# Homes of gathered rows and of weight tiles moved to byte addresses that are multiples of 512

## Chip, cores and metric

The kernel runs on one core of a Trainium2 chip. The metric is the device time of one execution in microseconds (us). The engines are TensorE (PE, with its weight loads as PEld), VectorE (DVE), ScalarE (ACT), GpSimd (POOL) and SyncE (SP). A core has 16 DMA engines, which all queues share.

## What is computed

One layer of a decoder, on 1024 prompt rows and 8 sample rows of 1024 float32 values. A mixer (projection, gated convolution, chunked spatial gating, output projection) is followed by a retrieval network, which is nearly all of the time:

```python
def peer_block(xb, w_q, sub_keys, expert_u, expert_v):
    q = jnp.einsum('td,de->te', xb, w_q).reshape(tb, PEER_HEADS, 2, D_HALF)
    s = jnp.einsum('thpc,hpkc->thpk', q, sub_keys)
    sv, si = lax.top_k(s, PEER_TOPK)
    cand = sv[:, :, 0, :, None] + sv[:, :, 1, None, :]
    cv, ci = lax.top_k(cand.reshape(tb, PEER_HEADS, 256), PEER_TOPK)
    ...
    expert = (i1 * N_KEYS + i2).reshape(tb, PEER_HEADS * PEER_TOPK)
    g = jax.nn.softmax(cv, axis=-1)
    act = jax.nn.gelu(jnp.einsum('tkd,td->tk', expert_u[expert], xb))
    return jnp.einsum('tk,tkd->td', g * act, expert_v[expert])
```

Each of the 1032 rows picks 128 of 16,384 experts (8 heads of 16), and reads a row of 4096 bytes from `expert_u` and one from `expert_v` for each of them: 1.08 GB of the 1.2 GB that the kernel moves.

## The kernel before

All buffers in the on-chip memory (SBUF, 128 partitions) are placed one behind the other, in the order in which `nc.sbuf_tensor` names them, each with a size that is rounded to 32 bytes per partition. So a buffer's address is what lies ahead of it in bytes, and nothing in the code asks for an alignment.

**Opening** (`begin`, to about 190 us): conditioning vectors, the mixer for the first 256 rows and the sample rows. Its own buffers, `mod` and `s_x` among them, lie in a stretch that the main part uses again.

**Main part** (`mix_and_peer`): 32 rounds. A round handles 32 of the 128 picks of each row in a block of 128 rows; four rounds make a block. POOL's instruction stream sets the order of the gathers. `gather_u` (L1323) fetches 128 rows of `expert_u`, one per partition, into one of `URING = 6` homes `u_rows`: four of them (`spare`) lie in the last fifth of the large tensor `wide`, two are tensors of their own. VectorE multiplies a home with the block's inputs `ps_x` and sums (`product`, L1810), and the home is free again (`dots_done`). `gather_v` (L1335) fetches 128 rows of `expert_v`, for 32 of the block's rows with four picks each, into one of `RING = 8` homes in `v_all`; TensorE sums them into `ps_y` in groups of four homes (`quad`, L2113), with weights from `spread`. From the second round on the two kinds alternate, so a round has 64 gathers, and there are 2064 in all with 16 for the sample rows.

Beside the gathers the mixer goes on for the other 768 rows, to about 1790 us: SP loads weight tiles of 512 KB through `w_ring` (two homes, L1222, 84 tiles), TensorE projects (L1923).

**The search** for the picks of one head (`retrieve_keys`, `retrieve_pairs`) runs on VectorE between the products. It takes the eight largest of 128 scores, writes the scores without them to `s_less` (L1725), takes the next eight from there, forms 256 sums in `cand`, and does the same with `cand_less` (L1751). The two parts of a head follow each other, some products apart, and no head begins before the one ahead has ended.

**The addresses**, by the sizes of the tensors in their order (bytes per partition from the start of SBUF):

| home | what lands there | before | remainder by 512 | after | remainder by 512 |
|---|---|---|---|---|---|
| `wide` (with 4 of 6 `u_rows`) | w_in, w_q, u rows | 25216 | 128 | 25600 | 0 |
| `v_all` | w_ada, w_out, v rows | 111232 | 128 | 111616 | 0 |
| `w_ring0`, `w_ring1` | weight tiles | 179584, 183680 | 384 | 180224, 184320 | 0 |
| `u_rows5` | u rows | 193952 | 416 | 188416 | 0 |
| `u_rows4` | u rows | 198048 | 416 | 192512 | 0 |
| `hT`, `yT`, `x1_in`, `out_rows`, `gate_b`, `h2_in` | rows of 4 KB | | 128 | | 0 |

The rows of the expert tables start at multiples of 4096 bytes within their tables, before and after. The two homes in `yT` that the last gathers use are in the table's last line.

Of the kernel before, what the change touches and what calls it, by code (L numbers as in the profile page):

```python
# [6 lines left out]
F32 = mybir.dt.float32  # L7
# [7 lines left out]
P = 128  # L15
D = 1024
# [8 lines left out]
KEYS = 128  # L25
# [38 lines left out]
def build(nc, t):  # L64
    scratch = {
        "mod": nc.dram_tensor("mod_rows", (9, 6, D), F32, kind="Internal").ap(),
        "x1": nc.dram_tensor("x1_rows", (NBLK * P, D), F32, kind="Internal").ap(),
        "h2": nc.dram_tensor("h2_rows", (NBLK * P, D), F32, kind="Internal").ap(),
    }
    with ExitStack() as ctx:  # L70
        ident = ctx.enter_context(nc.sbuf_tensor("ident", [P, P], F32))
        keysT = ctx.enter_context(nc.sbuf_tensor("keysT", [P, HEADS * 2, KEYS], F32))

        wide = ctx.enter_context(nc.sbuf_tensor("wide", [P, KD * IN_DIM], F32))
        slots = [wide[:, s * KD * CONV:(s + 1) * KD * CONV].rearrange("p (k n) -> p k n", k=KD) for s in range(5)]
        w_in = dict(zip("vchbu", slots))
        w_q = slots[0:4]
        gate2_w = [wide[:, a:a + 2 * D].rearrange("p (k n) -> p k n", k=2)
                   for s in (4, 2) for a in (s * KD * CONV, s * KD * CONV + 2 * D)]
        spare = [wide[:, a:a + D] for a in range(4 * KD * CONV, 5 * KD * CONV, D)]  # L80
        h2_in = ctx.enter_context(nc.sbuf_tensor("h2_in", [P, D], F32))
        v_all = ctx.enter_context(nc.sbuf_tensor("v_all", [P, KD * D], F32))
        w_out = v_all[:, :].rearrange("p (k n) -> p k n", k=KD)
        wsT = ctx.enter_context(nc.sbuf_tensor("wsT", [P, G, P], F32))
        hold = {
            "ident": ident, "keysT": keysT, "w_in": w_in, "w_out": w_out, "w_q": w_q, "v_all": v_all, "wsT": wsT,
            "h2_in": h2_in, "gate2_w": gate2_w, "wide": wide,
            "hT": ctx.enter_context(nc.sbuf_tensor("hT", [P, KD, PASS], F32)),
            "yT": ctx.enter_context(nc.sbuf_tensor("yT", [P, KD, PASS], F32)),
            "x_rows": [ctx.enter_context(nc.sbuf_tensor(name, [P, D], F32)) for name in ("x1_in", "out_rows")],  # L90
            "gate1_b": ctx.enter_context(nc.sbuf_tensor("gate_b", [P, D], F32)),
            "feature": ctx.enter_context(nc.sbuf_tensor("feature", [P, 5, KD], F32)),
            "gain_f": ctx.enter_context(nc.sbuf_tensor("gain_f", [P, G], F32)),
            "conv_f": ctx.enter_context(nc.sbuf_tensor("conv_w_f", [P, CB, 3], F32)),
            "bs_b": ctx.enter_context(nc.sbuf_tensor("bs_b", [P, G, P], F32)),
            "tail": ctx.enter_context(nc.sbuf_tensor("tail", [P, CB, 2], F32)),
            "r1": ctx.enter_context(nc.sbuf_tensor("r1", [P, NBLK - 1], F32)),
            "y_junk": ctx.enter_context(nc.sbuf_tensor("y_junk", [P, D], BF16)),
            "eps": ctx.enter_context(nc.sbuf_tensor("p_eps", [P, 1], F32)),
            "zero": ctx.enter_context(nc.sbuf_tensor("zero_f", [P, 1], F32)),  # L100
            "one": ctx.enter_context(nc.sbuf_tensor("one", [P, 1], F32)),
            "warm": ctx.enter_context(nc.sbuf_tensor("warm", [P, 1], F32)),
            "count_i": ctx.enter_context(nc.sbuf_tensor("count_i", [P, TOPK], mybir.dt.int32)),
            "zeros": ctx.enter_context(nc.sbuf_tensor("zeros", [P, P], BF16)),
            "ps_m": ctx.enter_context(nc.psum_tensor("ps_m", [P, D], F32)),
        }
        held = {
            "wq_landed": [ctx.enter_context(nc.semaphore(f"wq_landed{i}")) for i in range(4)],
            "x_landed": [ctx.enter_context(nc.semaphore(f"x_landed{j}")) for j in range(2)],
            **{name: ctx.enter_context(nc.semaphore(name)) for name in (*EVERY_PASS, *ACROSS)},  # L110
        }
        opening = begin(nc, t, scratch, hold, held, ctx)
        main = mix_and_peer(nc, t, scratch, hold, held, spare, ctx)
        block = ctx.enter_context(nc.Block())

        @block.sync
        def _(sp):
            opening["sync"](sp)
            main["sync"](sp)

        @block.gpsimd
        def _(pool):
            main["constants"](pool)
            opening["gpsimd"](pool)
            main["gpsimd"](pool)

        @block.scalar
        def _(act):
            main["scalar"](act, opening["scalar"](act))

        @block.tensor
        def _(pe):
            main["tensor"](pe, opening["tensor"](pe))

        @block.vector
        def _(dve):
            main["vector"](dve, opening["vector"](dve))
# [804 lines left out]
def mix_and_peer(nc, t, scratch, hold, held, spare, outer):  # L942
# [4 lines left out]
    URING = 6  # L947
# [23 lines left out]
    out_rows_done, h2_first, ada_done, ada_added, mod_stored, gate2_stored, stored = [held[n] for n in ACROSS[:7]]  # L971
# [15 lines left out]
    def sb(name, shape, dt=F32):  # L987
        return outer.enter_context(nc.sbuf_tensor(name, shape, dt))
# [2 lines left out]
        return outer.enter_context(nc.semaphore(name))  # L991

    w_ring = [sb(f"w_ring{i}", [P, KD // 2, 2 * P]) for i in range(2)]
    dev_z = sb("dev_z", [P, 2 * (2 + PASS)])
    v_dev = dev_z[:, 0:2 * PASS].rearrange("p (g b c) -> p g b c", g=2, b=2)
    v_norm = sb("v_norm", [P, 2, 2, P])
# [2 lines left out]
    z = dev_z[:, :].rearrange("p (i n) -> p i n", i=2)  # L999
    shift1_f, scale1_f, gate1_f, shift2_f, scale2_f = [feature[:, n, :] for n in range(5)]  # L1000

    u_rows = spare + [sb(f"u_rows{s}", [P, D]) for s in range(URING - 1, len(spare) - 1, -1)][::-1]
    h2T_main = sb("h2T", [P, KD, P])
    v_rows = [v_all[:, s * D:(s + 1) * D] for s in range(RING)]

    q_sb = sb("q_sb", [P, QCOLS])
    qT_sb = sb("qT_sb", [P, QCOLS])
    s_sb = sb("s_sb", [P, 2, KEYS])
    s_less = sb("s_less", [P, 2, KEYS])
    top_v = sb("top_v", [P, 2, TOPK])  # L1010
    top_i = sb("top_i", [P, 2, TOPK], U32)
    top_f = sb("top_f", [P, 2, TOPK])
    cand = sb("cand", [P, TOPK, TOPK])
    cand_less = sb("cand_less", [P, CAND])
    pair_v = sb("pair_v", [P, TOPK])
    pair_i = sb("pair_i", [P, TOPK], U32)
    pair_hl = sb("pair_hl", [P, 2, TOPK], U32)
# [295 lines left out]
    def gpsimd(pool):  # L1313
# [2 lines left out]

        def gather_u(g, idx):

            if g >= WIDE * ROUNDS + URING:
                pool.wait_ge(sample_dots, g - WIDE * ROUNDS - URING + 1)  # L1320
            elif g >= URING:
                pool.wait_ge(dots_done, g - URING + 1)
            pool.indirect_dma_start(u_rows[g % URING][:, :], None, t["expert_u"][0],  # L1323
                                    bass.IndirectOffsetOnAxis(ap=idx, axis=0)).then_inc(u_landed[g % URING], 16)
# [19 lines left out]
        for n in range(ROUNDS + 1):  # L1344
            if n == 6 * (PASSES - 1) + 1:
                pool.wait_ge(o_done, KD // 2 * (PASSES - 1))
                pool.memset(spread_s, 0.0).then_inc(spread_zeroed, 1)
            for i in range(WIDE):
                if n == 0 and i in (16, 20, 24, 27):
                    if i == 16:  # L1350
                        pool.wait_ge(v_idx_ready, 1)
                    gather_first(2 * (16, 20, 24, 27).index(i))
                if n < ROUNDS:
                    if n == 0 and i == 0:
                        pool.wait_ge(u_half_ready, n + 1)
                    if i == (TOPK if n == 0 else 0):
                        pool.wait_ge(u_idx_ready, n + 1)
                    gather_u(WIDE * n + i, u_idx[n % KEPT][:, i:i + 1])
                elif i < NS:
                    if i == 0:  # L1360
                        pool.wait_ge(s_idx_ready, 4)
                    gather_u(WIDE * n + i, s_idx[:, i // 2, i % 2:i % 2 + 1])
                if n >= 2 or n == 1 and i >= RING:
                    if i == 0:
                        pool.wait_ge(v_idx_ready, n)
                    m = tile_at(i)
                    g = TILES * (n - 1) + i
                    gather_v(g if n < ROUNDS or i < TILES // 2 else g + NS, v_idx[(n - 1) % KEPT][:, m:m + 1])
                    if n == ROUNDS and i == TILES // 2 - 1:
                        for e in range(NS):  # L1370
                            gather_v(g + 1 + e, s_idx[:, e // 2, e % 2:e % 2 + 1])
# [846 lines left out]
```

## Time and profile before

| | us |
|---|---|
| median of 3 runs | 3072.79 |
| lowest, highest | 3072.71, 3074.43 |
| the profiled execution, its own time | 3074.09 |
| its span in the profile | 3072.0 |
| PE busy | 1804.3 (59%) |
| VectorE busy | 1960.1 (64%) |
| POOL busy | 1977.8 (64%) |
| bytes moved | 1206.15 MB, mean 393 GB/s |

The 2.1 us between the span and the profiled execution's own time lie outside the instructions that the profile shows. "Share of 16 engines" of a DMA queue is the time of its packets, summed, against 16 times the span; packets of one engine can overlap a little, so the shares of a full stretch can sum to a few per cent over 100.

### The profile page before, as it was taken

The page shows a single profiled execution, that of the slowest core. Times are in us where ns is not written, and L with a number is a line of the kernel's source. Part 1 is how long each engine was busy: PE and PEld are TensorE (multiplying, and loading weights), DVE is VectorE, ACT ScalarE, POOL GpSimd, SP SyncE. Part 2 cuts the span into 40 slices and gives each one's busy share as a digit, 9 for nine tenths or more (in the row PEclk, how much of TensorE's full clock was granted, in tenths as well). Part 3 has the DMA queues.
Part 4 walks back from the last instruction along what each step waited for, and adds up shares of the span by engine and source line. Part 5 has one row for each costly group of instructions (what it writes and reads, how often), then busy time and mean ns, then how long its engine had stood idle before and what let it go on. Part 6 is the DMA issues. An engine that isn't in the chain of part 4 may idle for free.

```text
span 3072.0 us, 28072 instructions
## 1 busy us (share of the span) xinstructions
PE 1804.3 (59%) x9033; PEld 912.8 (30%) x9033; DVE 1960.1 (64%) x5181; ACT 407.8 (13%) x1087; POOL 1977.8 (64%) x2119
## 2 busy tenths in 40 slices
PE   6975766664666767456666654455555555554335
PEld 3743434331333334223333321122222221211001
DVE  1278666666666765566665566677777777777442
ACT  1022010012201001121010111011101111110001
POOL 0146666666666666676666667777777777776775
PEclk9987878876778788777888775667677667666557
DMA  9779999999999999999999999999999999999998
GB/s 335 288 278 384 404 402 392 403 405 409 398 403 397 404 404 397 408 400 403 403 395 402 399 410 402 390 409 410 406 404 395 410 409 401 408 402 392 406 409 328
DMA packets 374319, 1206.15 MB, mean 393 GB/s; under 512 B 38461, under 2 KB 86993, under 8 KB 374174
## 3 DMA queue, kind: packets, MB, share of 16 engines
q0 software_dynamic: 298336, 1083.61, 89.3%
q1 hardware_dynamic: 70798, 117.86, 10.7%
q10 hardware_dynamic: 5040, 2.90, 0.4%
q8 instruction: 73, 1.20, 0.2%
q14 instruction: 72, 0.59, 0.0%
HBM read 1195.46 MB, written 8.76 MB: 392 GB/s over the span
## 4 chain that ended last, share of the span: by engine, by line
DMA 45%; POOL 20%; PE 14%; DVE 10%; issue 9%; ACT 1%; ACTq 1%; POOLq 0%; DVEq 0%
DMA v_all<-in_expert_v_dram,v_idx 21%; DMA wide<-in_expert_u_dram,u_idx 15%; POOL v_all L1335 10%; DMA u_rows<-in_expert_u_dram,u_idx 8%; PE ps_y L2113 7%; POOL wide L1323 6%; POOL u_rows L1323 3%; DVE wide L1810 3%; DVE u_rows L1810 2%; PE ps_a L2055 1%; PE ps_n L582 1%; PE ps_m L582 1%; DVE pick L1767 1%; PE ps_m L654 1%; ACT h2T L1450 1%
## 5 line engine op out<-in xcount | busy, mean ns | idle before, releaser
L2113 PE MATMUL ps_y<-v_all,spread 128*32 128x512 f32 x4032 | 809.3, 944 | 1080.1 <-DMA v_all<-in_expert_v_dram,v_idx 1067.6
L1335 POOL DMA_INDIRECT v_all<-in_expert_v_dram,v_idx x1008 | 954.2, 947 | 546.2 <-PE ps_y L2113 277.9
L1810 DVE CUSTOM_DVE_ANT_0 wide<-wide,ps_x 128x1024 f32<-128x1024 f32 x684 | 826.8, 1219 | 586.2 <-DMA wide<-in_expert_u_dram,u_idx 554.3
L1323 POOL DMA_INDIRECT wide<-in_expert_u_dram,u_idx x684 | 649.8, 950 | 232.9 <-issue 163.2
L2113 PEld LDWEIGHTS ps_y<-v_all,spread 128*32 128x32 f32 x4032 | 159.3, 145 | 1507.1 <-issue 1484.0
L1810 DVE CUSTOM_DVE_ANT_0 u_rows<-u_rows,ps_x 128x1024 f32<-128x1024 f32 x340 | 411.9, 1219 | 292.4 <-DMA u_rows<-in_expert_u_dram,u_idx 277.0
L1323 POOL DMA_INDIRECT u_rows<-in_expert_u_dram,u_idx x340 | 322.8, 949 | 117.7 <-issue 78.4
L2055 PE MATMUL ps_a<-wide,h2T 128*128 128x256 f32 x1024 | 269.3, 421 | 8.2 <-ACT h2T L1450 6.3
L2055 PEld LDWEIGHTS ps_a<-wide,h2T 128*128 128x128 f32 x1024 | 212.3, 214 | 114.1 <-issue 72.2
L1923 PE MATMUL ps_m<-hT,w_ring 128*128 128x256 f32 x768 | 194.2, 409 | 0.0
L1923 PEld LDWEIGHTS ps_m<-hT,w_ring 128*128 128x128 f32 x768 | 156.1, 210 | 48.5 <-issue 27.1
L1513 ACT ACTIVATE act_u<-dot 128x32 f32<-128x32 f32 x32 | 7.3, 229 | 817.8 <-DVE dot L1810 817.8
L1462 ACT ACTIVATE q_sb<-ps_a 128x256 f32<-128x256 f32 x72 | 27.7, 384 | 535.1 <-PE ps_a L2055 535.1
L1923 PE MATMUL ps_m<-yT,w_ring 128*128 128x256 f32 x384 | 98.2, 412 | 0.0
L1923 PEld LDWEIGHTS ps_m<-yT,w_ring 128*128 128x128 f32 x384 | 78.4, 211 | 28.1 <-issue 17.0
L1810 DVE DVE_READ_ACCUMULATOR2_ANT dot<- 128x1 f32 x1024 | 84.5, 83 | 0.0
L393 POOL DMA_DIRECT2D mod_rows<-mod x4 | 2.4, 600 | 116.0 <-DVE mod L770 116.0
L2071 PE MATMUL ps_a<-keysT,qT_sb 128*128 128x128 f32 x288 | 51.2, 300 | 34.1 <-ACT qT_sb L1466 34.1
L1767 DVE TENSOR_TENSOR pick<-count,pair_f 128x256 f32<-128x256 f32 x144 | 55.2, 424 | 2.5
L1773 DVE TENSOR_TENSOR pick<-pick,top_f 128x256 f32<-128x256 f32 x144 | 54.3, 418 | 0.0
L1778 DVE TENSOR_REDUCE pick_f<-pick 128x16 f32<-128x256 f32 x144 | 53.1, 409 | 0.0
L2071 PEld LDWEIGHTS ps_a<-keysT,qT_sb 128*128 128x128 f32 x288 | 37.5, 190 | 51.2 <-ACT qT_sb L1466 51.2
(326 smaller groups left out, 1841.7 us busy)
## 6 DMA issues: line engine op xcount, KB each, us to landing
w_ring<-in_w_in_dram SPq DMA_DIRECT2D x60, 512.0 KB, 10.6
v_all<-in_w_ada_dram SPq DMA_DIRECT2D x20, 1024.0 KB, 8.4
v_all<-in_expert_v_dram,v_idx POOLq DMA_INDIRECT x1008, 10.0
w_ring<-in_w_out_dram SPq DMA_DIRECT2D x24, 512.0 KB, 10.6
wide<-in_expert_u_dram,u_idx POOLq DMA_INDIRECT x684
wide<-in_w_in_dram SPq DMA_DIRECT2D x5, 2048.0 KB, 21.4
wide<-in_w_q_dram SPq DMA_DIRECT2D x4, 2048.0 KB, 15.7
out_rows<-in_x_prompt_dram SPq DMA_DIRECT2D x13, 512.0 KB, 6.7
```

The source lines that it names most:

```text
L582: last = pe.matmul(place(kind, i), w_in[kind][:, k, i * P:(i + 1) * P], hT[:, k, :], start=(k == 0), stop=(k == KD - 1))
L654: last = pe.matmul(bank[j], hT[:, k, j * P:(j + 1) * P], w_in["v"][:, k, :], start=(k == 0), stop=(k == KD - 1))
L1323: pool.indirect_dma_start(u_rows[g % URING][:, :], None, t["expert_u"][0], bass.IndirectOffsetOnAxis(ap=idx, axis=0)).then_inc(u_landed[g ...
L1335: pool.indirect_dma_start(home[:, :], None, t["expert_v"][0], bass.IndirectOffsetOnAxis(ap=idx, axis=0)).then_inc(landed, 16)
L1767: own.did(dve.tensor_tensor(pick[:, p, :, :], count[:, :].rearrange("p (o r) -> p o r", o=1).to_broadcast([P, TOPK, TOPK]), pair_f[:, p, : ...
L1773: own.did(dve.tensor_tensor(pick[:, p, :, :], pick[:, p, :, :], top_f[:, p:p + 1, :].to_broadcast([P, TOPK, TOPK]), ALU.mult))
L1778: own.did(dve.tensor_reduce(pick_f[:, p, :], pick[:, p, :, :], AX, ALU.add))
L1810: dve.tensor_tensor_reduce(rows[:, :], rows[:, :], x, 1.0, 0.0, ALU.mult, ALU.add, acc).then_inc(done, 1)
L1923: last = pe.matmul(place(kind, i, part), w_ring[half][:, k, part * P:(part + 1) * P], rhs[:, half * (KD // 2) + k, :], start=False, stop=( ...
L2055: last = pe.matmul(flat_a[:, 0:QCOLS], h2T_of(blk)[:, k, :], w_q[h // 2][:, k, h % 2 * QCOLS:(h % 2 + 1) * QCOLS], start=(k == 0), stop=(k ...
L2071: last = pe.matmul(flat_a[:, p * P:(p + 1) * P], qT_sb[:, p * P:(p + 1) * P], keysT[:, 2 * h + p, :], start=True, stop=True)
L2113: last = pe.matmul(ps_y[32 * j:32 * j + 32, c * HALF:(c + 1) * HALF], spread[n % 2][:, 32 * m:32 * m + 32], homes[j][0][:, c * HALF:(c + 1 ...
```

## The change

Two unused tensors are put in: `lead` (384 bytes) at the front, which moves the tensors behind it, and `filler` (256 bytes) at the end of those that live throughout. The two `u_rows` tensors are allocated right behind `w_ring`, ahead of `dev_z`. `s_less` has no memory of its own any more: it is a view of `cand_less`, which has the same 1024 bytes. With that `u_rows4` comes to lie over the end of `mod` and over `s_x`, buffers of the opening, so POOL waits for `gate2_stored` (SP's four stores of `mod` to DRAM, L362) ahead of the first gather to it. There is a `gate2_stored` wait in SP's stream before, ahead of the first two weight tiles.

```diff
--- before.py
+++ after.py
@@ -67,7 +67,9 @@
         "x1": nc.dram_tensor("x1_rows", (NBLK * P, D), F32, kind="Internal").ap(),
         "h2": nc.dram_tensor("h2_rows", (NBLK * P, D), F32, kind="Internal").ap(),
     }
+    FILL = 64
     with ExitStack() as ctx:
+        ctx.enter_context(nc.sbuf_tensor("lead", [P, 96], F32))
         ident = ctx.enter_context(nc.sbuf_tensor("ident", [P, P], F32))
         keysT = ctx.enter_context(nc.sbuf_tensor("keysT", [P, HEADS * 2, KEYS], F32))
 
@@ -102,6 +104,7 @@
             "warm": ctx.enter_context(nc.sbuf_tensor("warm", [P, 1], F32)),
             "count_i": ctx.enter_context(nc.sbuf_tensor("count_i", [P, TOPK], mybir.dt.int32)),
             "zeros": ctx.enter_context(nc.sbuf_tensor("zeros", [P, P], BF16)),
+            "filler": ctx.enter_context(nc.sbuf_tensor("filler", [P, FILL], F32)),
             "ps_m": ctx.enter_context(nc.psum_tensor("ps_m", [P, D], F32)),
         }
         held = {
@@ -991,6 +994,7 @@
         return outer.enter_context(nc.semaphore(name))
 
     w_ring = [sb(f"w_ring{i}", [P, KD // 2, 2 * P]) for i in range(2)]
+    u_rows = spare + [sb(f"u_rows{s}", [P, D]) for s in range(URING - 1, len(spare) - 1, -1)][::-1]
     dev_z = sb("dev_z", [P, 2 * (2 + PASS)])
     v_dev = dev_z[:, 0:2 * PASS].rearrange("p (g b c) -> p g b c", g=2, b=2)
     v_norm = sb("v_norm", [P, 2, 2, P])
@@ -999,19 +1003,18 @@
     z = dev_z[:, :].rearrange("p (i n) -> p i n", i=2)
     shift1_f, scale1_f, gate1_f, shift2_f, scale2_f = [feature[:, n, :] for n in range(5)]
 
-    u_rows = spare + [sb(f"u_rows{s}", [P, D]) for s in range(URING - 1, len(spare) - 1, -1)][::-1]
     h2T_main = sb("h2T", [P, KD, P])
     v_rows = [v_all[:, s * D:(s + 1) * D] for s in range(RING)]
 
     q_sb = sb("q_sb", [P, QCOLS])
     qT_sb = sb("qT_sb", [P, QCOLS])
     s_sb = sb("s_sb", [P, 2, KEYS])
-    s_less = sb("s_less", [P, 2, KEYS])
     top_v = sb("top_v", [P, 2, TOPK])
     top_i = sb("top_i", [P, 2, TOPK], U32)
     top_f = sb("top_f", [P, 2, TOPK])
     cand = sb("cand", [P, TOPK, TOPK])
     cand_less = sb("cand_less", [P, CAND])
+    s_less = cand_less[:, :].rearrange("p (h k) -> p h k", h=2)
     pair_v = sb("pair_v", [P, TOPK])
     pair_i = sb("pair_i", [P, TOPK], U32)
     pair_hl = sb("pair_hl", [P, 2, TOPK], U32)
@@ -1316,6 +1319,8 @@
 
         def gather_u(g, idx):
 
+            if g == len(spare):
+                pool.wait_ge(gate2_stored, 16 * 4)
             if g >= WIDE * ROUNDS + URING:
                 pool.wait_ge(sample_dots, g - WIDE * ROUNDS - URING + 1)
             elif g >= URING:
```

The instructions of all engines and their order stay as they are. The two places at which the streams read otherwise follow. On POOL, at the first gathers of the main part (`wide` is a home in `spare`), before and after:

```order
43 L1315 MEMSET spread 128x1024 [waits stored]
44 L1315 MEMSET spread 128x1024
45 L1323 DMA wide<-in_expert_u_dram,u_idx 128x1024 [waits u_half_ready]
46 L1323 DMA wide<-in_expert_u_dram,u_idx 128x1024 x3
47 L1323 DMA u_rows<-in_expert_u_dram,u_idx 128x1024 x2
48 L1323 DMA wide<-in_expert_u_dram,u_idx 128x1024 [waits dots_done] x4
```

```order
45 L1328 DMA wide<-in_expert_u_dram,u_idx 128x1024 [waits u_half_ready]
46 L1328 DMA wide<-in_expert_u_dram,u_idx 128x1024 x3
47 L1328 DMA u_rows<-in_expert_u_dram,u_idx 128x1024 [waits gate2_stored]
48 L1328 DMA u_rows<-in_expert_u_dram,u_idx 128x1024
49 L1328 DMA wide<-in_expert_u_dram,u_idx 128x1024 [waits dots_done] x4
```

The fifth gather has a wait that it did not have, and 2059 gathers stand behind it on POOL. The other place is VectorE's search, where `s_less` reads `cand_less` in three rows per head, and nothing else differs.

## Rows read from the trace of the kernel before

**Rows 1.** the page: busy, then DMA share and GB/s in 40 slices, then queues

```profile
PE 1804.3 (59%) x9033; PEld 912.8 (30%) x9033; DVE 1960.1 (64%) x5181; ACT 407.8 (13%) x1087; POOL 1977.8 (64%) x2119
...
DMA  9779999999999999999999999999999999999998
GB/s 335 288 278 384 404 402 392 403 405 409 398 403 397 404 404 397 408 400 403 403 395 402 399 410 402 390 409 410 406 404 395 410 409 401 408 402 392 406 409 328
...
q0 software_dynamic: 298336, 1083.61, 89.3%
q1 hardware_dynamic: 70798, 117.86, 10.7%
```

**Rows 2.** waits: engine, line, released by: total us, times, longest us

```profile
PE ps_y L2113 <- DMA v_all<-in_expert_v_dram,v_idx: 1067.6, 223, 16.1
...
DVE wide L1810 <- DMA wide<-in_expert_u_dram,u_idx: 554.3, 414, 5.8
...
POOL v_all L1335 <- PE ps_y L2113: 278.5, 172, 5.0
DVE u_rows L1810 <- DMA u_rows<-in_expert_u_dram,u_idx: 277.0, 196, 3.9
...
POOL wide L1323 <- DVE dot L1810: 66.6, 148, 3.2
```

**Rows 3.** stages: busy us (instructions) per engine, granted clock, DMA share, GB/s

```profile
core 0: us, PE busy (x) PEld busy (x) DVE busy (x) ACT busy (x) POOL busy (x), PEclk, DMA share, GB/s
300.00:1780.00 1480.00, 955.56 (x4552) 525.13 (x4552) 949.12 (x2443) 205.75 (x531) 973.19 (x1027) 0.79 1.03 402
1780.00:3045.00 1265.00, 616.53 (x2888) 238.84 (x2892) 862.45 (x2327) 141.08 (x401) 909.89 (x961) 0.67 1.02 404
```

**Rows 4.** DMA queues from 2980 to 3030 us, gathers alone

```profile
DMA packets 5623, 20.48 MB, mean 410 GB/s; under 512 B 624, under 2 KB 624, under 8 KB 5622
...
q0 software_dynamic: 5622, 20.47, 102.7%
```

**Rows 5.** DMA queues from 330 to 380 us, gathers and weight tiles

```profile
DMA packets 6603, 20.20 MB, mean 404 GB/s; under 512 B 617, under 2 KB 2034, under 8 KB 6599
```

**Rows 6.** DMA queues from 1130 to 1180 us, gathers and weight tiles

```profile
DMA packets 7089, 20.11 MB, mean 402 GB/s; under 512 B 626, under 2 KB 2703, under 8 KB 7088
...
q0 software_dynamic: 4788, 17.44, 88.2%
q1 hardware_dynamic: 2300, 2.65, 15.0%
```

**Rows 7.** the page, DMA issues: count, KB each, median us to landing

```profile
w_ring<-in_w_in_dram SPq DMA_DIRECT2D x60, 512.0 KB, 10.6
...
v_all<-in_expert_v_dram,v_idx POOLq DMA_INDIRECT x1008, 10.0
w_ring<-in_w_out_dram SPq DMA_DIRECT2D x24, 512.0 KB, 10.6
wide<-in_expert_u_dram,u_idx POOLq DMA_INDIRECT x684
```

**Rows 8.** all DMA issues: two plain transfers, and the gathers to u_rows

```profile
out_rows<-in_x_prompt_dram SPq DMA_DIRECT2D x13, 512.0 KB, 6.7
u_rows<-in_expert_u_dram,u_idx POOLq DMA_INDIRECT x340, 10.0
...
x_rows<-out_rows SPq DMA_DIRECT2D x7, 512.0 KB, 6.7
```

**Rows 9.** timeline of POOL late in the run: start us, busy us, [idle before]

```profile
2996.97 0.94 POOL L1335 DMA_INDIRECT v_all<-in_expert_v_dram,v_idx  x1 [0.30 <-issue]
2998.22 0.94 POOL L1323 DMA_INDIRECT wide<-in_expert_u_dram,s_idx  x1 [0.30 <-issue]
2999.46 0.94 POOL L1335 DMA_INDIRECT v_all<-in_expert_v_dram,v_idx  x1 [0.30 <-issue]
```

**Rows 10.** timeline of POOL at the first gathers: start us, busy us, [idle before]

```profile
192.14 0.94 POOL L1323 DMA_INDIRECT wide<-in_expert_u_dram,u_idx  x1 [0.30 <-issue]
193.38 0.94 POOL L1323 DMA_INDIRECT u_rows<-in_expert_u_dram,u_idx  x1 [0.30 <-issue]
194.63 0.94 POOL L1323 DMA_INDIRECT u_rows<-in_expert_u_dram,u_idx  x1 [0.30 <-issue]
```

**Rows 11.** timeline of SP: the issue behind its wait for gate2_stored

```profile
192.80 0.95 SPq L1222 DMA_DIRECT2D w_ring<-in_w_in_dram  x2
```

**Rows 12.** line 362, stores of mod: ns min/median/max, first and last start us

```profile
L362 SPq DMA_DIRECT2D mod_rows<-mod x4: 316/320/323, 188.2 to 189.3; - x4
```

**Rows 13.** instructions on tile s_less: count, ns min/median/max

```profile
L1725 DVE MATCH_REPLACE8 s_less<-top_v,s_sb x144: 273/276/279, 180.3 to 2803.6; 128x128 f32<-128x128 f32 x144
```

## The prediction

> **What bounds the kernel now.** I read first the slices of the page [rows 1]. From the fifth slice on, but for the last, the 16 DMA engines are busy at 9 tenths or more, at about 400 GB/s, while no compute engine is above 64% of the span. The stages say the same [rows 3]: the DMA share is 1.03 with weight tiles beside the gathers (300 to 1780 us, 402 GB/s) and 1.02 with gathers almost alone (1780 to 3045 us, 404 GB/s). That is 2745 of the 3072 us. The waits agree [rows 2]: TensorE's summing waits 1067.6 us for gathered `v_all` rows, VectorE's products wait 554.3 and 277.0 us for `u_rows`, against 278.5 and 66.6 us in which POOL waits for a home. Homes are short only because what is in flight takes 10.0 us to land [rows 7, 8]. So what counts is how much DMA engine time one packet takes. All the rest of the change matters only if it keeps the DMA engines idle.
>
> **What a packet costs.** A gather is 128 packets of 4096 bytes and 16 of 4 bytes, one to each engine (5623 packets, 624 of them under 512 B, in [rows 4]). In 50 us the 16 engines have 800 us of time, and they are full. Let a packet cost a fixed f and its bytes at a rate r. Gathers alone: 5623 f + 20.48 MB / r = 800 us [rows 4]. With 1 KB pieces of weight tiles: 6603 packets and 20.20 MB [rows 5], or 7089 and 20.11 MB [rows 6], in the same 800 us. The differences give f x r = 0.28 MB / 980 = 286 bytes and 0.37 MB / 1466 = 252 bytes. The mean, 269 bytes, in the first equation gives r = 22.0 MB / 800 us = 27.5 GB/s for an engine and f = 9.8 ns (9.2 to 10.4). A 4 KiB row costs 149 + 10 = 159 ns, a gather 8 x 159 + 10 = 1.28 us. The megabytes are rounded, so f is good to about one ns. This f is the only part that an address can change, and it holds all else that a packet costs as well.
>
> **The change part by part.**
>
> Homes at multiples of 512. The packets that land in them from 200 us on: 2064 gathers x 128, and 84 weight tiles of 512 KB in 1 KB pieces (60 + 24, [rows 7]) x 512, which makes 264,192 + 43,008 = 307,200, or 19,200 for each engine. Each ns of f is worth 19.2 us. From below the gain is bounded by f gone altogether: 9.8 x 19.2 = 188 us. I take zero, for three reasons. First, f does not grow with the number of 512-byte blocks that a packet touches: with a price per block, it would be part of r. One block more (nine in place of eight for a 4 KiB row at a remainder of 128) then costs nothing beyond its bytes, and the bytes are the same. If the edges were filled up to whole blocks of 512 bytes, that would be 512 bytes more per row, against the 269 that f is worth, so that is excluded. Second, the homes differ already: `wide` and `v_all` have a remainder of 128, the two `u_rows` tensors one of 416, and the gathers to either land after 10.0 us in the median [rows 7, 8]. Third, a plain store of 512 KB from `out_rows` writes to DRAM rows that begin at multiples of 4096, and lands after 6.7 us, as the load of `out_rows` from `x_prompt` does, which writes at a remainder of 128 [rows 8]. That is weak, since both medians hold mostly queueing. The stages at 410 GB/s leave no other slack that an address could win back.
>
> The Trainium skill, "DMA: Bandwidth & Descriptors", section "How a descriptor splits into AXI transactions", says that a transaction can read less than 256 bytes but must begin at a multiple of 256, so that a transfer which begins elsewhere pays for bytes ahead of its start. The gathers read from multiples of 4096 and write at the remainder, so as it stands the rule takes nothing from them; no row here shows a write at a multiple of 256 in SBUF.
>
> The same page (section "Specifications") gives 435 GB/s for 16 engines, 27.2 for one. By that figure f would be (1280 - 8 x 150.6) / 9 = 8.4 ns, an estimate from the page, a little under what rows give.
>
> The wait of POOL for `gate2_stored`. Queued behind it are 2059 gathers, and through them VectorE's products. SP has the same wait in its stream ahead of its weight tiles, and passes it at 192.80 us at the latest [rows 11]. POOL issues its fifth gather at 193.38 [rows 10] and has nothing to do in the 0.30 us ahead of it, so the wait is over 0.3 to 0.6 us before it is met. I take zero. If that cover is gone, the DMA engines, not full there (the third slice moves 278 GB/s, [rows 1]), pass a delay on nearly whole, one for one.
>
> The shared scratch. The search's first part writes 144 rows of `s_less` at 276 ns [rows 13] and ends with them before the second part writes `cand_less`, on one engine that works in order. No row is longer and no wait is new: zero. If an operation in the search did get longer by 0.1 us for each of 72 heads, the 7 us would lie beside the 831 us in which VectorE waits for rows.
>
> Engine operands at other addresses (products, sums, `spread`). No trace shows an effect, and a product longer by 1% is 12 us in 1024, again beside the 831 us. Zero. The new tensors carry no work.
>
> Sum: 0. The profiled execution took 3074.09 us (span 3072.0 and 2.1 around it), 1.3 us over the median of 3072.79, and no part of the sum needs scaling from the one to the other, so I forecast the median, **3072.8 us**.
>
> **The rivals.**
>
> *A: the lead-in is paid for on writes too (faster).* Every packet would cost the bytes between its start and the multiple of 256 below it: 128 bytes for most homes (remainders 128 and 384), 160 for `u_rows4` and `u_rows5`. 128 bytes at 27.5 GB/s are 4.7 ns, so 19.2 x 4.7 = 90 us. POOL caps it late: its gathers start 1.245 us apart [rows 9] against 1.28 for the DMA engines, so at 961 gathers [rows 3] no more than 961 x 0.035 = 34 us can go there, where 4.7 ns x 8 x 961 = 36 us would be. In all 88 us: **2985 us**. For it: it fits within f. Against it: the equal landings at remainders 128 and 416, and it has to be half of f. This would be the page's rule, carried from reads to writes.
>
> *B: a smaller part of f goes (faster).* An extra piece at an edge costs one or two steps of 32 bytes, 1.2 to 2.3 ns: 22 to 45 us, **3028 to 3050 us**. For it: f has no explanation in the rows, and one step is below what they can tell.
>
> *C: aligned homes get in each other's way (slower).* All homes would now begin at the same place of a 512-byte block, and 16 engines write them at once with SBUF's readers beside them; if that costs each packet one step of 32 bytes (1.2 ns) in writing, it is 19,200 x 1.2 = 22 us, **3095 us**. It decides from 6.1 us / 19,200 = 0.32 ns per packet. Against it: 288 bytes of difference between homes are invisible now.
>
> *D: POOL's wait is real (slower at the most by little).* SP issues the last of the four stores at 189.3 us [rows 12]. If they landed 10.6 us after that, as weight tiles do [rows 7], POOL would start its fifth gather near 200 us, 7 us late: **3080 us**. SP's issue at 192.80 speaks against it.
>
> *E: the change does not do what it says.* The addresses in the table follow from sizes alone and are all 0 by 512, so a null result (**3073 us**) could not be put down to homes that stayed where they were, and the case has no chance of its own.
>
> **How the numbers follow.** A measurement of this kernel can tell about 0.2%, 6.1 us, from no change. No change within 0.2%: 0.62, with a range of its own from 3068 to 3078. A: 0.10. B: 0.14. C: 0.10, D: 0.04. So faster 0.24, same 0.62, slower 0.14. The range from 3025 to 3085 holds the forecast, B, D and the small end of C, about 0.82; A and most of C are left out.
>
> **What would show it.** Right: gathers alone still move 410 GB/s late in the run, about 5620 packets in 50 us, with the same waits of TensorE (1068 us) and of VectorE (831 us), and POOL's fifth gather still has 0.3 us of idle time ahead of it. A would show a gather per 1.245 us there, 5780 packets and 421 GB/s, and POOL waiting less for homes. B shows 413 to 416 GB/s. C shows 407 GB/s in the same stretch. D shows idle time at the fifth gather. What would make me wrong is a cost per packet that is the same for every remainder but zero, since no home in the trace of before has that remainder.

## The result, and the profile after

| | before | after |
|---|---|---|
| median (lowest to highest), us | 3073.61 (3072.71 to 3075.18) | 2999.03 (2997.47 to 2999.19) |
| ratio after to before, 95% interval | | 0.9756 (0.9744 to 0.9768) |
| the profiled execution, its own time | 3074.09 | 2999.05 |
| its span | 3072.0 | 2997.0 |

The change makes the kernel 74.6 us (2.4%) faster. The forecast was no change (3072.8 us), and the time lies below the range of 3025 to 3085. Times here and below are medians of executions in the kernel's fast state; one execution of 3142.80 us (before) and one of 3074.92 us (with `v_all` and `u_rows` at 128) were in a slow one and are left out. The page of the changed kernel: busy time, then DMA share and GB/s in 40 slices, then the two large queues (packets, MB, share of 16 engines). It answers to [rows 1].

```profile
PE 1789.4 (60%) x9033; PEld 905.5 (30%) x9033; DVE 1956.2 (65%) x5181; ACT 407.5 (14%) x1087; POOL 1972.5 (66%) x2119
...
DMA  9779999999999999999999999999999999999998
GB/s 343 276 272 388 416 416 409 416 411 420 412 415 416 412 416 397 418 418 416 416 408 417 408 420 415 399 419 420 417 417 400 418 419 415 419 410 400 416 419 339
...
q0 software_dynamic: 298336, 1083.61, 89.1%
q1 hardware_dynamic: 70798, 117.86, 10.7%
```

Packets and bytes are the same to the last one; from the fifth slice to the last but one they move 397 to 420 GB/s where they moved 390 to 410. The waits, as in [rows 2]:

```profile
PE ps_y L2118 <- DMA v_all<-in_expert_v_dram,v_idx: 1012.6, 222, 15.8
...
DVE wide L1815 <- DMA wide<-in_expert_u_dram,u_idx: 509.7, 394, 5.7
...
DVE u_rows L1815 <- DMA u_rows<-in_expert_u_dram,u_idx: 253.8, 191, 3.8
POOL v_all L1340 <- PE ps_y L2118: 208.2, 141, 5.0
...
POOL wide L1328 <- DVE dot L1815: 51.6, 100, 3.4
```

TensorE waits 55 us less for `v_all` rows, VectorE 68 us less for its rows, and POOL waits less, too, for homes that TensorE frees (208.2 against 278.5 us). VectorE and POOL are busy within 0.3% of what they were, TensorE 0.8% less; the time came out of waiting for DMA. By stage (columns as in [rows 3]):

```profile
300.00:1740.00 1440.00, 945.57 (x4564) 521.54 (x4568) 948.29 (x2444) 205.62 (x531) 974.53 (x1031) 0.79 1.03 414
1740.00:2970.00 1230.00, 612.41 (x2882) 234.82 (x2878) 858.56 (x2325) 140.72 (x401) 901.69 (x956) 0.68 1.02 414
```

Both stages gained: 402 to 414 GB/s and 404 to 414. Where the 75 us lie is told by the last use of a weight tile. The same row of the tile's view, before and then after (count, ns min/median/max, first and last start in us):

```profile
L1923 PE MATMUL ps_m<-yT,w_ring x384: 379/379/796, 562.6 to 1776.5; 128*128 128x256 f32 x192
```

```profile
L1928 PE MATMUL ps_m<-yT,w_ring x384: 379/379/797, 554.7 to 1732.4; 128*128 128x256 f32 x192
```

The stage with weight tiles ends 44.1 us earlier (1732.4 against 1776.5), and from there to the end of the span it is 1264.6 against 1295.5 us, 30.9 less. DMA packets in 50 us with no weight tiles (680 to 730 us), answering to [rows 4], and then with them (1390 to 1440 us), answering to [rows 5, 6]. The first stretch has no pieces of 1 KB, but it is not gathers alone: 720 of its packets are plain transfers of rows of 4 KB (its queues stand below).

```profile
DMA packets 5760, 20.99 MB, mean 420 GB/s; under 512 B 639, under 2 KB 639, under 8 KB 5758
...
q0 software_dynamic: 5038, 18.35, 89.7%
q1 hardware_dynamic: 720, 2.62, 12.8%
```

```profile
DMA packets 7229, 20.76 MB, mean 415 GB/s; under 512 B 632, under 2 KB 2680, under 8 KB 7226
```

5760 packets in 50 us stand against 5623. With the 4-byte packets at 9 ns, which is their median in both traces, and the engines full, a 4 KB packet takes (800 - 639 x 0.009) us / 5121 = **155.1 ns**, and by [rows 4] it took (800 - 624 x 0.009) / 4999 = **158.9 ns**. In the row with weight tiles 2048 packets are pieces of 1 KB, some 4547 are of 4 KB and two, of 16 KB, come to about 2 us: (800 - 5.7 - 705.3 - 2) / 2048 = 42.5 ns, where [rows 6] gives 46.5 in the same way. For each engine 16,512 x 3.8 + 2688 x 4.0 ns = 74 us, all of the gain. The next question is what in the address a packet pays for.

POOL's new wait is over before POOL meets it, as forecast. Its first gathers (start, busy, idle before), and SP's issue behind the same wait, answering to [rows 10, 11]:

```profile
193.14 0.94 POOL L1328 DMA_INDIRECT wide<-in_expert_u_dram,u_idx  x1 [0.31 <-issue]
194.38 0.93 POOL L1328 DMA_INDIRECT u_rows<-in_expert_u_dram,u_idx  x1 [0.30 <-issue]
195.62 0.94 POOL L1328 DMA_INDIRECT u_rows<-in_expert_u_dram,u_idx  x1 [0.30 <-issue]
```

```profile
193.80 0.40 SPq L1225 DMA_DIRECT2D w_ring<-in_w_in_dram  x1
```

The fifth gather, at 194.38 us, has the usual 0.30 us of idle time ahead of it, 0.6 us after SP went on.

### The profile page after: what moved, and what is told of

Same layout as the page of the kernel before. It is cut to its first block, busy times and chain, and to the rows that moved or that the text cites. A ratio compares the mean times of both kernels' runs of the same rounds, so it can differ in the third digit from the quotient of the medians.

```text
span 2997.0 us, 28072 instructions
## 1 busy us (share of the span) xinstructions
PE 1789.4 (60%) x9033; PEld 905.5 (30%) x9033; DVE 1956.2 (65%) x5181; ACT 407.5 (14%) x1087; POOL 1972.5 (66%) x2119
## 4 chain that ended last, share of the span: by engine, by line
DMA 34%; POOL 25%; PE 16%; DVE 11%; issue 11%; ACT 2%; ACTq 1%; POOLq 0%; DVEq 0%
DMA v_all<-in_expert_v_dram,v_idx 21%; POOL v_all L1340 12%; PE ps_y L2118 9%; POOL wide L1328 8%; DMA wide<-in_expert_u_dram,u_idx 8%; POOL u_rows L1328 4%; DMA u_rows<-in_expert_u_dram,u_idx 4%; DVE wide L1815 3%; PE ps_a L2060 2%; DVE u_rows L1815 2%; PE ps_n L585 1%; PE ps_m L1928 1%; PE ps_m L585 1%; DVE pick L1772 1%; PE ps_m L657 1%
```

## The experiments

All start from the changed kernel. A home's remainder is from here on that of its address by 256. The first four move everything at once, by the size of the unused tensor `lead`:

```diff
-        ctx.enter_context(nc.sbuf_tensor("lead", [P, 96], F32))
+        ctx.enter_context(nc.sbuf_tensor("lead", [P, 128], F32))
```

(128 columns shift by 128 bytes; 104, 112, 152 and 160 columns by 32, 64, 224 and 256.)

**Shift by 256.**

> The changed kernel with all homes moved by 256 bytes, so that each (wide, v_all, w_ring, both u_rows) has a remainder of 256 by 512 and of 0 by 256. Theory L (lead-in): a packet pays the bytes between the multiple of 256 below its home and the home, in steps of 32 bytes; here none, so 2999 us as the changed kernel, and 418 GB/s late in the run. Theory E (any edge): a home that is not at a multiple of 512 costs each packet the same whatever the remainder; here 3073 us as before. Theory O (not the address): what made the time shorter is the order of the buffers, the shared scratch or POOL's wait; here 2999 us too, as in every shift.

Measured: 2998.06 us, ratio to before 0.9752 (0.9735 to 0.9768). Multiples of 512 are not needed, multiples of 256 do as well, and theory E in its wording (a home not at a multiple of 512) falls.

**Shift by 128.**

> The changed kernel with all homes moved by 128 bytes: remainder 128 everywhere, and the new wait and the shared scratch kept. Theory L: four steps of 32 bytes, which is what most homes had before (only the two u_rows had five, by 256); the 74 us of the change go back but for about 3 us (340 of 2064 gathers with a step less), 3068 to 3074 us. Theory E: 3073 us. Theory O: 2999 us. This run undoes the addresses and keeps all the rest of the change, so by L and E alike the wait and the scratch are worth nothing.

Measured: 3074.17 us, ratio 1.0000 (0.9990 to 1.0009). The wait of POOL, the shared scratch and the new order of the buffers are all in this kernel, and together they are worth nothing within 0.1%; the addresses are worth the whole gain. (The shifts move the engines' operands along with the homes; what tells the two apart comes with the single homes below.) Theory O falls. DMA packets in 50 us of gathers alone, from 2000 to 2050 us of this kernel and then from 2480 to 2530 us of the one shifted by 256:

```profile
DMA packets 5610, 20.45 MB, mean 409 GB/s; under 512 B 625, under 2 KB 625, under 8 KB 5606
```

```profile
DMA packets 5754, 20.97 MB, mean 419 GB/s; under 512 B 639, under 2 KB 639, under 8 KB 5752
```

5610 and 5754: the speed of before and the speed of after.

**Shift by 32.**

> The changed kernel with all homes moved by 32 bytes. Theory L: one step. By 74 us for four steps a step is 18.6 us, so 3018 us (up to 3022 by 1.2 ns for each of 19,200 packets per engine). Theory E: 3073 us, since no home is at a multiple of 512. Theory O: 2999 us. A theory by which only multiples of 64 are good would put this run at or above 3073 us too, which the shift by 64 tells from E.

Measured: 3079.00 us, ratio 1.0017 (1.0007 to 1.0026).

**Shift by 224.**

> The changed kernel with all homes moved by 224 bytes, the largest remainder by 256 in steps of 32. Theory L: seven steps, 7 x 18.6 = 130 us over the changed kernel: 3129 us, 56 us slower than before. Theory E: 3073 us. Theory O: 2999 us. This run and the shift by 32 have the same number of 256-byte blocks under each packet, so a price per block touched gives both the same time, and a price for the bytes ahead of the start tells them apart by 110 us.

Measured: 3077.99 us, ratio 1.0012 (1.0003 to 1.0022). One step and seven steps of 32 bytes cost the same, so theory L, in which the bytes ahead of the start are paid for, is out by some 60 us on one side and 51 on the other. At each remainder tried it is one price, to within 5 us, for homes that are not at a multiple of 256. That is theory E with 256 in the place of 512. The packets of 4 KB and of 1 KB are whole multiples of 256 bytes, so one that begins off a multiple of 256 touches just one block of 256 bytes more than an aligned one, whatever the remainder; a price for that block and a price for the start itself cannot be told apart by these runs.

**Shift by 64** (written down after the other shifts were measured).

> The changed kernel with all homes moved by 64 bytes. The shifts by 32 and by 224 gave 3079 and 3078 us, that by 128 gave 3074. Theory C: a home that is not at a multiple of 256 has one price (75 us), and one that is not even at a multiple of 64 a small one more (5 us): 3074 us here. Theory D: the small one falls with distance from 256 or from 128 in some other way: 3076 to 3079 us.

Measured: 3075.92 us, ratio 1.0005 (0.9995 to 1.0015), between 3074.17 (shift by 128) and 3079.00 and 3077.99 (32 and 224). That lies between theory C's 3074 and the lower end of theory D's 3076 to 3079. A small extra there is: all ten executions each at 32 and at 224 (3077.17 to 3082.64 us) lie above all ten at 128 (3071.78 to 3075.76). How it goes with the remainder is open, since the 64's (3073.94 to 3078.64) overlap both.

The next four leave one home at a remainder of 128, with all others in the table of addresses at multiples of 256. Unused tensors of 128 bytes are put around it, here for `v_all`:

```diff
+        ctx.enter_context(nc.sbuf_tensor("pad_a", [P, 32], F32))
         v_all = ctx.enter_context(nc.sbuf_tensor("v_all", [P, KD * D], F32))
+        ctx.enter_context(nc.sbuf_tensor("pad_b", [P, 32], F32))
```

For `wide` it is `lead` at 64 columns and a pad behind `wide`; for `w_ring` `FILL = 32` and a pad behind it; for the two `u_rows` tensors a pad ahead of them; the last two also have a pad ahead of the opening's own buffers, which lie under the main part's.

> The changed kernel (2999 us) with v_all alone at a remainder of 128; wide, w_ring, both u_rows and the row buffers stay at multiples of 256. Theory P (a fixed price for each packet that lands in such a home, and nothing for others): 75 us / 19,200 packets per engine is 3.9 ns; 1016 gathers x 8 packets = 8128 per engine, 32 us: 3031 us. Theory S (one stream of such packets slows all packets of the DMA engines): most of the 75 us, 3050 to 3073 us. Theory B (a price by bytes): 47% of the bytes, 35 us: 3034 us.

> The changed kernel with wide alone at a remainder of 128: four of six homes of gather_u, and the weights that are loaded to wide in the opening. Theory P: 696 gathers x 8 = 5568 packets per engine x 3.9 ns = 22 us: 3021 us, and up to 3 us more for some 600 packets per engine of the opening. Theory S: 3050 to 3073 us. Theory B: 32% of the bytes, 24 us: 3023 us.

> The changed kernel with the two homes of weight tiles, w_ring, alone at a remainder of 128. Their packets are pieces of 1 KB: 84 tiles x 512 / 16 = 2688 packets per engine, but only 44 of some 1130 MB. Theory P: 2688 x 3.9 to 4.8 ns = 10 to 13 us: 3010 to 3012 us. Theory B: 4% of 75 us = 3 us: 3002 us. Theory S: 3050 us or more. This run tells a price per packet from one per byte.

> The changed kernel with the two u_rows tensors alone at a remainder of 128: 348 gathers, 2784 packets of 4 KB per engine, about as many packets as the weight tiles have but four times the bytes. Theory P: 11 us: 3010 us, the same as the run with w_ring. Theory B: 16% of 75 us = 12 us: 3011 us, four times the run with w_ring. Theory S: 3050 us or more. The four runs with one home each should sum to 75 us by P.

| home at 128 | share of the gathers | measured, us | ratio to before |
|---|---|---|---|
| `v_all` | about half | 2999.32 | 0.9760 (0.9745 to 0.9775) |
| `wide` | a third | 2997.83 | 0.9753 (0.9738 to 0.9768) |
| `w_ring` | none (all weight tiles) | 2997.54 | 0.9752 (0.9739 to 0.9766) |
| both `u_rows` | a sixth | 2997.61 | 0.9752 (0.9738 to 0.9765) |

All three theories missed: the four parts, which should sum to 75 us by theory P, cost nothing one by one. VectorE's products read `wide` and `u_rows` and TensorE's sums read `v_all`, so operands at a remainder of 128 cost nothing either. Yet a home at 128 does slow a DMA. In the opening, from 52 to 62 us, the DMA engines do little but load `w_in` into `wide`. DMA packets there with `wide` at 128, and then with `v_all` at 128 and `wide` aligned:

```profile
DMA packets 1945, 3.89 MB, mean 389 GB/s; under 512 B 52, under 2 KB 52, under 8 KB 1944
```

```profile
DMA packets 2028, 4.07 MB, mean 407 GB/s; under 512 B 48, under 2 KB 48, under 8 KB 2027
```

1945 against 2028 packets, 389 against 407 GB/s. The same window tells the kernels apart throughout: 380 to 389 GB/s in the eight with `wide` off a multiple of 256, 405 to 407 in the six with it on one. So the price is there when nearly all packets of a stretch go to such a home, and gone when they are mixed with enough others. That suggests two limits in the way of a packet: one that depends on the home, and one that does not, of 155.2 ns for 4 KB. If what flows is buffered between them, only the larger of the two averages counts. Half of the gathers at 158.9 ns and half at x are free if x is at most 151.5 ns. The bytes of a row alone are 149 ns by the prediction's fit, so there is room for such an x; 150.6 ns was taken. The Trainium skill, "DMA: Bandwidth & Descriptors", section "Specifications", gives a ceiling of 435 GB/s for 16 ports of 32 bytes at 850 MHz. That is 27.2 GB/s for one, by which 4096 bytes take 150.6 ns, an estimate from the page; no row here shows an engine at that rate.

**Two homes at a time.** The next three were written down with numbers from that model. The first combines the edits for `wide` and `v_all` (`h2_in`, which lies between them, moves along):

```diff
-        ctx.enter_context(nc.sbuf_tensor("lead", [P, 96], F32))
+        ctx.enter_context(nc.sbuf_tensor("lead", [P, 64], F32))
 ...
         v_all = ctx.enter_context(nc.sbuf_tensor("v_all", [P, KD * D], F32))
+        ctx.enter_context(nc.sbuf_tensor("pad_b", [P, 32], F32))
```

> The changed kernel with wide and v_all at a remainder of 128, w_ring, both u_rows and yT at multiples of 256: 83% of the gathers land in such homes. Each of the two alone cost nothing. Theory M (a limit on writing beside another limit, only the larger average counts): with all homes at 128 a 4 KB packet takes 158.9 ns, with none 155.2, and since half of the packets at 128 cost nothing, packets to aligned homes must be written in 151.5 ns or less. With 150.6 (their bytes alone) the mean is 0.83 x 158.9 + 0.17 x 150.6 = 157.5 ns: 1.5% more than 155.2 with gathers alone (18 us) and 0.5% with weight tiles beside them (8 us), 3025 us. Theory T (a share of aligned packets, whatever its size, does away with the cost): 2999 us. Theory X (it is not the homes, but a buffer that lay at a multiple of 256 in all the fast runs, such as hT, yT, x1_in or out_rows): 2999 us.

> The changed kernel with v_all and both u_rows at a remainder of 128: 66% of the gathers. Theory M: a mean of 0.66 x 158.9 + 0.34 x 150.6 = 156.1 ns, 0.6% over 155.2 with gathers alone (7 us), nothing with weight tiles beside them: 3006 us; if aligned packets are written faster than 150.6 ns, 2999 us. Theory T and theory X: 2999 us.

The third has the first's edits and the pads for the `u_rows` tensors:

> The changed kernel with all homes of gathers at a remainder of 128 (wide, v_all, both u_rows) and w_ring and the row buffers at multiples of 256. Theory M: with gathers alone nothing is left to average with, 158.9 ns against 155.2, 2.4% of 1230 us = 29 us; with weight tiles beside them a tile's aligned 1 KB packets bring part of it back, 1.4% of 1440 us = 20 us: 3048 us. Theory T: 3000 us in the stage with weight tiles, before's speed in the other, 3029 us. Theory X: 2999 us. This run tells X from M and T by 30 us or more.

| homes at 128 | share of gathers | model M, us | measured, us | ratio to before |
|---|---|---|---|---|
| `v_all`, `u_rows` | 66% | 3006 | 3010.05 | 0.9791 (0.9770 to 0.9812) |
| `wide`, `v_all` | 83% | 3025 | 3027.62 | 0.9845 (0.9827 to 0.9863) |
| `wide`, `v_all`, `u_rows` | 100% | 3048 | 3050.77 | 0.9921 (0.9904 to 0.9939) |

Theories T and X forecast 2999 us for the first two, and X also for the third; both are out. Model M is too low by 3 to 4 us in each. Part of that closeness is two errors that offset each other. Split at the last use of a weight tile, as above, one profile of each gives:

| homes at 128 | last use of a tile, us | above the changed kernel (M) | rest of the span, us | above the changed kernel (M) |
|---|---|---|---|---|
| none (the changed kernel) | 1732.4 | | 1264.6 | |
| `v_all` | 1731.1 | -1.3 (0) | 1265.2 | 0.6 (0) |
| `v_all`, `u_rows` | 1737.6 | 5.2 (0) | 1270.4 | 5.8 (7) |
| `wide`, `v_all` | 1746.8 | 14.4 (8) | 1279.3 | 14.7 (18) |
| `wide`, `v_all`, `u_rows` | 1756.5 | 24.1 (20) | 1292.5 | 27.9 (29) |

M has the stage with tiles too cheap by 4 to 6 us, and the late one too dear by 1 to 3. The speed with gathers alone tests it most directly. DMA packets in 50 us late in the run: with `v_all` at 128 and then with `v_all` and `u_rows` (2880 to 2930 us), with `wide` and `v_all` and with all three (2900 to 2950 us):

```profile
DMA packets 5751, 20.96 MB, mean 419 GB/s; under 512 B 638, under 2 KB 638, under 8 KB 5749
```

```profile
DMA packets 5729, 20.87 MB, mean 417 GB/s; under 512 B 637, under 2 KB 637, under 8 KB 5728
```

```profile
DMA packets 5674, 20.65 MB, mean 413 GB/s; under 512 B 635, under 2 KB 635, under 8 KB 5673
```

```profile
DMA packets 5623, 20.47 MB, mean 409 GB/s; under 512 B 626, under 2 KB 626, under 8 KB 5622
```

A gather is 524,352 bytes in 8 packets of t ns and one of 9 ns on each engine. With t = 155.2 (the other limit), 156.1, 157.5 and 158.9 ns that is 419, 417, 413 and 410 GB/s. The rows have 419, 417, 413 and 409. Over the whole of 1800 to 2900 us, with all dips, it is 413, 411, 408 and 404 GB/s (413 in the changed kernel, 403 before). The packets' own records go the same way. In the same 1100 us a 4 KB packet is on record with a mean of 160.7 ns in the changed kernel, 160.9 with `v_all` at 128, then 161.9, 163.0 and 164.6, and 164.6 before. The median stays at 159 to 160 ns in all of them (records of one engine overlap a little, so they are above the 155.1 ns of the rate), and with `v_all` alone 95% are still at 159 or less; with all three 5% take 172 or more. That fits one limit that all packets meet and another that holds up only some of them. Sums and speeds bear model M out as arithmetic; what the two limits are made of no run shows.

## Why the prediction was wrong

**The bound: right.** The DMA engines' time per packet is what counts. The instructions and packets are the same in number, and 3.8 ns less for a packet is the whole gain.

**The homes, taken at zero: wrong, by 74.6 us.** This is the step that failed. Its first reason was that f does not grow with the blocks a packet touches, so one block more costs nothing beyond its bytes. The two fits share one trait: all their packets to these homes begin off a multiple of 256. A price that each of them pays once, whatever its size and remainder, then sits whole within f, and no comparison among them can find it. A price per block touched is just such a case: the blocks that go with the size are in r, but the one more is the same for every packet, and it is in f. The shifts by 32 and 224 show a price of this kind, 3.8 ns of a 4 KB packet by the rates above, out of the 9.8 of f. The second reason, equal landings at remainders of 128 and 416, is true and says nothing, for the same cause. The third, the store that lands after 6.7 us as the load does, compares transfers that both touch SBUF off a multiple of 256, one reading there and one writing. Only the last sentence of the prediction had it: no home in that trace had the remainder zero. A bound worth up to 188 us with nothing in the trace on one side of it called for a forecast or a range that reaches further than 3025.

**Rival A: near in time (2985 us against 2999), wrong in mechanism.** It asked for a price by the bytes ahead of the start, and one on every packet. The shifts refute the first, the single homes the second. The Trainium skill, "DMA: Bandwidth & Descriptors", section "How a descriptor splits into AXI transactions", has transactions read from multiples of 256, with the bytes ahead of a start that is off one fetched and paid for. As far as 256 goes, the writes measured here behave alike (2998.06 us with a shift of 256, 3074.17 with 128). A price by the bytes ahead, carried over to writes, they do not show: 3079.00 us with 32 bytes ahead and 3077.99 with 224.

**Rival A's cap by POOL: not what holds the kernel.** POOL late in the run (start, busy, idle before), answering to [rows 9]:

```profile
2903.38 0.94 POOL L1328 DMA_INDIRECT u_rows<-in_expert_u_dram,u_idx  x1 [0.31 <-issue]
2904.62 0.94 POOL L1340 DMA_INDIRECT v_all<-in_expert_v_dram,v_idx  x1 [0.30 <-issue]
2905.87 0.94 POOL L1328 DMA_INDIRECT wide<-in_expert_u_dram,u_idx  x1 [0.30 <-issue]
```

Its gathers start 1.24 us apart, and the DMA engines take 1.25 (8 x 155.2 + 9 ns). The two are so close that POOL could pass for the second limit. It is not: in the stretch from 680 to 730 us shown above, POOL issued 36 gathers in 50 us, one in 1.39, plain transfers took up the rest, and the engines moved the same 420 GB/s. Its gathers in that stretch (count, median us to landing), and then the packets of the same stretch with `v_all` at 128:

```profile
v_all<-in_expert_v_dram,v_idx POOLq DMA_INDIRECT x18, 10.9
wide<-in_expert_u_dram,u_idx POOLq DMA_INDIRECT x12, 11.0
u_rows<-in_expert_u_dram,u_idx POOLq DMA_INDIRECT x6, 10.9
```

```profile
DMA packets 5761, 20.99 MB, mean 420 GB/s; under 512 B 640, under 2 KB 640, under 8 KB 5759
```

So the second limit hides the price with POOL out of the way, too. But little is left late: a further 0.01 us per gather, and POOL would set the pace.

**Rivals B to D.** B had the right sign, and a part of f did go, as it said; the 74.6 us are above its 22 to 45. C's sign was wrong. D: the cover of POOL's wait held, and the shift by 128 bounds wait, scratch and order together at 0.1% either way. The shared scratch at zero: right by the same run. The engine operands at zero: right for homes, by the runs with one home at 128, and VectorE's busy time (1956.2 against 1960.1 us) shows none for the rest.

## What to carry to other kernels

Where the DMA engines are full, place buffers that DMA writes from DRAM at multiples of 256 bytes within a partition: it costs a few hundred bytes of padding, and it was 2.4% here. The homes need not all be aligned; with half of the gathers to aligned ones the gain was whole, and with a third it was still 64 of the 75 us, so where space is short the busiest come first. And when a fit of costs to a trace gives a fixed term, ask what all its samples have in common before ruling a cause out of that term.

## What was not expected of the hardware

- Homes off a multiple of 256 cost alike to within 5 of 75 us: 3079.00, 3075.92, 3074.17 and 3077.99 us with shifts of 32, 64, 128 and 224 bytes, against 2998.06 with 256 and 2999.03 with none.
- The cost is not additive. `v_all`, `wide`, `w_ring` and `u_rows` alone at 128: 0 us each within about 4 us. All gather homes: 52 us. All homes: 75 us. Two limits of which the larger average counts (158.9 and 150.6 ns for writing 4 KB off and on a multiple of 256, 155.2 ns for the rest) gave the three mixed cases to 4 us, with errors of up to 6 us by stage. What the limit of 155.2 ns is was not tried; that it may be on the reading side is only a guess. The 150.6 ns are an estimate, taken ahead of the runs and not measured by themselves.
- The slowdown shows where the DMA engines are full and most packets go to homes off a multiple of 256: with `wide` at 128, loads to it ran at 389 in place of 407 GB/s in the opening, while gathers to the same homes cost nothing later.
